# Prompt attention in head pairs: a pair every two blocks in place of a head every block

### Which function is being tuned?

```python
# MoBA, prompt: own block only, causal
s = jnp.einsum('bhqd,bhqnkd->bhqnk', qc, ks).astype(jnp.float32) * scale
s = jnp.where(mask, s, NEG_BIG)
p = jax.nn.softmax(s.reshape(B, H, qb, -1), axis=-1).reshape(s.shape)
o = jnp.einsum('bhqnk,bhqnkd->bhqd', p.astype(vs.dtype), vs)
# FoX
s = jnp.einsum('bhqd,bhkd->bhqk', qc, kh).astype(jnp.float32) * scale + ct[..., None] - c[:, :, None, :]
s = jnp.where(kpos[None, :] <= t[:, None], s, NEG_BIG)
p = jax.nn.softmax(s, axis=-1)
o = jnp.einsum('bhqk,bhkd->bhqd', p.astype(vh.dtype), vh)
```

### Which lines change?

Scores of a pair of heads are issued together in even blocks: for each tile of queries, the matmul of the even head (rows 0 to 63, into bank 5) and then that of the odd head (rows 64 to 127, into bank 6), then the bias matmuls of FoX heads. The probabilities of a pair are turned in the odd block that follows the next pair's scores, into the first 384 columns of the same two banks, after the next pair's scores have been read. The outputs of a pair are issued together, even head into the lower half of bank 7's partitions, odd head into the upper half. A pair's scores wait until the probabilities turned in these banks have been copied out. The mask, maxima, exponentials and copies of two heads are issued in odd blocks, the normalisations in even ones. The order of blocks, the work of the sample tokens and the recurrent heads stay. The eleventh head is alone in its pair.

```diff
--- before.py
+++ after.py
@@ -837,7 +837,7 @@
                     act.wait_ge(prompt_probs_turned, L * NH + n + 1)
                     if n >= 2:
                         act.wait_ge(prompt_out_ready, L * NH + n - 1)
-                    act.activation(probs_t[n % 2], PS[:, 6, 0:384], ACT.Copy).then_inc(prompt_probs_copied, 1)
+                    act.activation(probs_t[n % 2], PS[:, 5 + n % 2, 0:384], ACT.Copy).then_inc(prompt_probs_copied, 1)
 
                 def level_exp(l):
 
@@ -898,8 +898,9 @@
                         block_factors(q - 1)
                     if n == 2:
                         new_exp(q)
-                    if 1 <= i <= NH:
-                        prompt_exp(i - 1)
+                    if i % 2 == 1 and i <= NH:
+                        for h in range(i - 1, min(i + 1, NH)):
+                            prompt_exp(h)
                     if LEVEL0 - 1 <= i <= LEVEL0 + LEVELS - 1:
                         level_exp(i - LEVEL0 + 1)
                     if i == END0 - 2:
@@ -912,8 +913,9 @@
                         prompt_out_hi()
                     if n == 1 and q >= 1:
                         copy_weights(q - 1)
-                    if 3 <= i <= NH + 2:
-                        copy_probs(i - 3)
+                    if i % 2 == 1 and 3 <= i <= NH + 2:
+                        for h in range(i - 3, min(i - 1, NH)):
+                            copy_probs(h)
                 block_exp(BLOCKS - 1)
                 block_factors(DB - 1)
                 copy_weights(DB - 1)
@@ -1379,7 +1381,7 @@
                     dve.wait_ge(prompt_scores_ready, L * NH + h + 1)
                     if h >= 4:
                         dve.wait_ge(prompt_probs_turned, L * NH + h - 3)
-                    dve.tensor_tensor(probs[h % 4], PS[:, 5, 0:384], cst("causal"), ALU.add).then_inc(prompt_scores_read, 1)
+                    dve.tensor_tensor(probs[h % 4], PS[:, 5 + h % 2, 0:384], cst("causal"), ALU.add).then_inc(prompt_scores_read, 1)
 
                 def prompt_max(h):
 
@@ -1558,8 +1560,9 @@
                     q, n = divmod(i, NBLK)
                     if i >= 1:
                         block_stats(i - 1)
-                    if 1 <= i <= NH:
-                        prompt_mask(i - 1)
+                    if i % 2 == 1 and i <= NH:
+                        for h in range(i - 1, min(i + 1, NH)):
+                            prompt_mask(h)
                     if n == 0 and q >= 1:
                         gates(q - 1)
                     if i == LEVEL0 + 1:
@@ -1579,14 +1582,16 @@
                         sample_states()
                     if i + 1 < BLOCKS:
                         copy_keys(i + 1, 1)
-                    if i in (6, 8, 10, 12, 14, 15):
-                        copy_prompt_out((6, 8, 10, 12, 14, 15).index(i))
-                    if 1 <= i <= NH:
-                        prompt_max(i - 1)
+                    if i % 2 == 1 and 5 <= i <= NH + 4:
+                        copy_prompt_out((i - 5) // 2)
+                    if i % 2 == 1 and i <= NH:
+                        for h in range(i - 1, min(i + 1, NH)):
+                            prompt_max(h)
                     if n == 1 and q >= 1:
                         norms(q - 1)
-                    if 2 <= i <= NH + 1:
-                        prompt_norm(i - 2)
+                    if i % 2 == 0 and 2 <= i <= NH + 1:
+                        for h in range(i - 2, min(i, NH)):
+                            prompt_norm(h)
                     if LEVEL0 <= i <= LEVEL0 + 7:
                         level_factors(i - LEVEL0)
                     if LEVEL0 - 1 <= i <= LEVEL0 + LEVELS - 1:
@@ -1929,47 +1934,60 @@
                         last = te.transpose(PS[:, bank, ROWS * m:ROWS * m + ROWS], out_rows[:, 128 * m:128 * m + 128], ident[0:ROWS, 0:ROWS])
                     last.then_inc(outputs_turned, 1)
 
-                def prompt_scores(h):
-
-                    hf = h % 2
-                    r = slice(64 * hf, 64 * hf + 64)
-                    qt, kt = pt(T["qa"] + h // 2), pt(T["ka"] + h // 2)
-                    if h:
-                        te.wait_ge(prompt_scores_read, L * NH + h)
-                    for t in range(2):
-                        out = PS[:, 5, 128 * t:128 * t + 128 * (t + 1)]
-                        last = te.matmul(out, qt[r, 128 * t:128 * t + 128], kt[r, 0:128 * (t + 1)], start=True, stop=h < AH)
-                        if h >= AH:
-                            e = h - AH
-                            last = te.matmul(out, ident[0:BH, e:e + 1].to_broadcast([BH, 128]), ncn[:, 0:128 * (t + 1)], start=False, stop=True)
-                    last.then_inc(prompt_scores_ready, 1)
-
-                def turn_probs(n):
-
-                    te.wait_ge(prompt_probs_ready, L * 2 * NH + 2 * n + 2)
-                    if n == 0:
+                def pair_heads(p):
+
+                    return range(2 * p, min(2 * p + 2, NH))
+
+                def prompt_scores(p):
+
+                    if p == 0:
                         te.wait_ge(rows_copied_dve, L * 8 + 8)
                         te.wait_ge(rows_copied_act, L * 7 + 7)
-                        settle(te)
-                    if n:
-                        te.wait_ge(prompt_probs_copied, L * NH + n)
-                    for t in range(3):
-                        last = te.transpose(PS[:, 6, 128 * t:128 * t + 128], probs[n % 4][:, 128 * t:128 * t + 128], ident)
-                    last.then_inc(prompt_probs_turned, 1)
-
-                def prompt_out(n):
-
-                    pr, hf = divmod(n, 2)
-                    te.wait_ge(prompt_probs_copied, L * NH + n + 1)
-                    if pr and hf == 0:
-                        te.wait_ge(prompt_out_copied, L * 6 + pr)
+                    else:
+                        te.wait_ge(prompt_scores_read, L * NH + 2 * p)
+                    if p >= 2:
+                        te.wait_ge(prompt_probs_copied, L * NH + 2 * p - 2)
                     settle(te)
-                    g, c0 = (1, 64 * n) if n < AH else (3, 64 * (n - AH))
-                    c = 256 * (pr % 2)
-                    out = PS[64 * hf:64 * hf + 64, 7, c:c + SEQ]
-                    te.matmul(out, tok(0)[:, g * 384 + c0:g * 384 + c0 + 64], probs_t[n % 2][:, 0:256], start=True, stop=True)
-                    te.matmul(out[:, 128:256], tok(1)[:, g * 384 + c0:g * 384 + c0 + 64], probs_t[n % 2][:, 256:384], start=False, stop=True,
-                              skip_group_check=True).then_inc(prompt_out_ready, 1)
+                    for t in range(2):
+                        out = lambda h: PS[:, 5 + h % 2, 128 * t:128 * t + 128 * (t + 1)]
+                        for h in pair_heads(p):
+                            r = slice(64 * (h % 2), 64 * (h % 2) + 64)
+                            ins = te.matmul(out(h), pt(T["qa"] + p)[r, 128 * t:128 * t + 128], pt(T["ka"] + p)[r, 0:128 * (t + 1)], start=True, stop=h < AH)
+                            if t == 1 and h < AH:
+                                ins.then_inc(prompt_scores_ready, 1)
+                        for h in pair_heads(p):
+                            if h >= AH:
+                                ins = te.matmul(out(h), ident[0:BH, h - AH:h - AH + 1].to_broadcast([BH, 128]), ncn[:, 0:128 * (t + 1)], start=False, stop=True)
+                                if t == 1:
+                                    ins.then_inc(prompt_scores_ready, 1)
+
+                def turn_probs(p):
+
+                    heads = pair_heads(p)
+                    te.wait_ge(prompt_scores_read, L * NH + min(2 * p + 4, NH))
+                    for h in heads:
+                        te.wait_ge(prompt_probs_ready, L * 2 * NH + 2 * h + 2)
+                        for t in range(3):
+                            last = te.transpose(PS[:, 5 + h % 2, 128 * t:128 * t + 128], probs[h % 4][:, 128 * t:128 * t + 128], ident)
+                        last.then_inc(prompt_probs_turned, 1)
+
+                def prompt_out(p):
+
+                    heads = pair_heads(p)
+                    te.wait_ge(prompt_probs_copied, L * NH + heads[-1] + 1)
+                    if p >= 2:
+                        te.wait_ge(prompt_out_copied, L * 6 + p - 1)
+                    settle(te)
+                    c = 256 * (p % 2)
+                    sums = []
+                    for h in heads:
+                        at = 384 + 64 * h if h < AH else 3 * 384 + 64 * (h - AH)
+                        sums.append((PS[64 * (h % 2):64 * (h % 2) + 64, 7, c:c + SEQ], at, probs_t[h % 2]))
+                    for out, at, p_t in sums:
+                        te.matmul(out, tok(0)[:, at:at + 64], p_t[:, 0:256], start=True, stop=True)
+                    for out, at, p_t in sums:
+                        te.matmul(out[:, 128:256], tok(1)[:, at:at + 64], p_t[:, 256:384], start=False, stop=True,
+                                  skip_group_check=True).then_inc(prompt_out_ready, 1)
 
                 def products(n):
 
```

(12 more changed lines are left out.)

### Where does the old version spend its time?

The page is one execution under the profiler, slowest core; times in us unless marked ns, Lnnn a source line. Parts: engine busy times, 40 slices in busy tenths (PEclk is TensorE's granted clock), DMA queues, the critical chain, the costliest instruction groups (busy, mean ns, idle before and its releaser), DMA issues. The chain is left out here.

```text
span 1720.1 us, 35333 instructions
## 1 busy us (share of the span) xinstructions
PE 1608.1 (93%) x13333; PEld 1492.0 (87%) x13333; DVE 1059.7 (62%) x1800; ACT 666.5 (39%) x969; POOL 160.6 (9%) x329
## 2 busy tenths in 40 slices
PE   6999999979989689999999999999799887999998
PEld 6999999966666489999999999999567666999997
DVE  6666557646576476665566665666556755766654
ACT  4333332436453443333343333425554442433323
POOL 0000000022424200000000000000233431000000
PEclk9999999989999799999999999999898997999999
DMA  6544455556757444444444444554766773544444
GB/s 199 155 154 153 136 152 131 147 188 206 236 180 242 146 147 147 146 147 139 154 156 153 153 141 143 157 143 121 226 211 206 218 216 120 170 153 150 140 141 141
DMA packets 282107, 282.34 MB, mean 164 GB/s; under 512 B 42894, under 2 KB 270918, under 8 KB 281862
## 3 DMA queue, kind: packets, MB, share of 16 engines
q1 hardware_dynamic: 266210, 234.28, 44.8%
q0 software_dynamic: 14464, 46.48, 8.5%
q10 hardware_dynamic: 1316, 0.03, 0.1%
HBM read 274.34 MB, written 6.40 MB: 163 GB/s over the span
## 5 line engine op out<-in xcount | busy, mean ns | idle before, releaser
L1647 PE MATMUL PS<-xh,whi 128*128 128x320 f32 x1840 | 576.0, 313 | 12.7 <-DVE xl L965 7.0
L1647 PE MATMUL PS<-xl,whi 128*128 128x320 f32 x1840 | 569.2, 309 | 0.0
L1647 PE MATMUL PS<-xh,wlo 128*128 128x320 f32 x1840 | 569.2, 309 | 0.0
L644 ACT ACTIVATE whi<-raw 128x2048 fp32r<-128x2048 f32 (+2 forms) x181 | 331.1, 1829 | 571.5 <-PE PS L1647 566.9
L956 DVE TENSOR_TENSOR wlo<-raw,whi 128x2048 fp32r<-128x2048 f32 (+2 forms) x181 | 395.3, 2184 | 235.2 <-ACT whi L644 233.0
L1647 PEld LDWEIGHTS PS<-xh,whi 128*128 128x128 f32 x1840 | 346.1, 188 | 15.9 <-DVE wlo L956 10.1
L1647 PEld LDWEIGHTS PS<-xh,wlo 128*128 128x128 f32 x1840 | 346.1, 188 | 1.5
L1647 PEld LDWEIGHTS PS<-xl,whi 128*128 128x128 f32 x1840 | 345.9, 188 | 0.0
L1647 PE MATMUL PS<-hh,whi 128*128 128x320 f32 x704 | 217.7, 309 | 0.0
L1647 PE MATMUL PS<-hl,whi 128*128 128x320 f32 x704 | 217.5, 309 | 0.0
L1647 PE MATMUL PS<-hh,wlo 128*128 128x320 f32 x704 | 217.5, 309 | 0.0
(11 more groups left out here) (262 smaller groups left out, 1793.6 us busy)
## 6 DMA issues: line engine op xcount, KB each, us to landing
raw<-in_ffn_w_gate SPq DMA_DIRECT2D x45, 1024.0 KB
raw<-in_ffn_w_up SPq DMA_DIRECT2D x45, 1024.0 KB
raw<-in_ffn_w_down SPq DMA_DIRECT2D x32, 1024.0 KB
key_pages<-in_cache_moba_k SPq DMA_DIRECT2D x128, 192.0 KB, 2.8
value_pages<-in_cache_moba_v POOLq DMA_DIRECT2D x128, 192.0 KB, 3.2
raw<-in_w_in SPq DMA_DIRECT2D x46, 512.0 KB
key_pages<-in_cache_fox_k SPq DMA_DIRECT2D x128, 160.0 KB, 3.5
value_pages<-in_cache_fox_v POOLq DMA_DIRECT2D x128, 160.0 KB, 3.8
```

The source lines that it names most:

```text
L644: act.activation(whi[s][:, 0:nk, 0:w], raw[s][:, 0:nk, 0:w], ACT.Copy).then_inc(hi_done[s], 1)
L1647: last = te.matmul(out, w[wslot][r, kt, cols], x[r, at, :], start=start and n == 0 and m == 0, stop=stop and n == len(ktiles) - 1 and m == 2)
```

### How fast was the old version?

| what | before |
|---|---|
| median of 3 runs | 1723.29 us |
| profiled execution, own time | 1721.82 us |
| its span | 1720.1 us |
| TensorE matmul busy | 1608.1 us (93%) |
| VectorE busy | 1059.7 us (62%) |
| ScalarE busy | 666.5 us (39%) |
| GpSimd busy | 160.6 us (9%) |
| mean granted TensorE clock | 0.966 |
| matmuls of the prompt's scores, queries by keys (L1941), first and last start | 369.6 and 1280.4 us |

### What happened to the run time?

The edit hardly moved the run time (-0.36%).

The changed kernel takes 1718.22 us (median of 10 runs, 1713.61 to 1720.74), the kernel before 1723.37 us over 10 runs. The ratio is 0.9964, 95% interval 0.9951 to 0.9978: faster by 0.36%, about 6 us (5.2 us between the medians). The forecast was 1710 us, 13 us less. The profiled execution took 1720.74 us, span 1719.0 us; TensorE is busy 1596.4 us in it and was busy 1608.1 us before. It is the slowest of the ten and only 1.1 us faster than the profiled one before (1721.82 us), so what a single stretch gains in it must not be set equal to the gain of the whole.

A forecast was written before the change was run, and what follows sets the result against it. TensorE was taken to bound the stretch where the change acts: 9.4 us saved a layer, 19 in all, less 5 us of new waits, net 14 us, a little less for joints, giving 1710 us, range 1703 to 1719.

The forecast's parts named there:

- The mechanism: Prompt's attention on TensorE: paired heads' queries by keys and outputs overlap in array halves, saving 9.4 us a layer, 19 in all.
- One term: Prompt's scores on TensorE: pairing halves the query-by-key part, about 1.04 us a pair, five pairs a layer, 5.2 us.
- The price of the new wait: Next pair's scores wait for ScalarE's copies in two or three even blocks a layer: 0.8 to 1 us each, 5 in all.
- The way to slower that the forecast named: ScalarE and VectorE bursts delay pair scores and block scores 2.5 us in ten or so blocks: 25 against 19; slower 0.05.
- Overlap in halves: TensorE's row halves overlap in full, weight loads too: 0.09 us an instruction in alternating recurrent products, 0.21 in a first tile's query-by-key step.

### Why the gross gain was right and the net gain less than half of what was forecast

**What made the kernel faster: TensorE's queue for the prompt's attention got 19 us shorter, and the engine bounds these blocks.** In the two stretches from the first key pages to the first recurrent products its busy time fell from 163.0 to 144.2 us. A pair's queries by keys, and a pair's outputs, take what one head's took (0.42 against 0.41 us for the first tile of queries, 0.80 against 0.80 us). The forecast was 9.4 us a layer, 18.8 in all: 1.04 us a pair for the scores and 0.85 a pair for the outputs, bias matmuls and turning at their old cost. The mechanism was right; that the sum agrees to 0.1 us is luck. One term was too large: it gave every pair the saving of a FoX pair's queries by keys, and a MoBA head's scores took only 0.85 us before, so a MoBA pair saves 0.85. Two were left out: the bias matmuls (0.64 and 1.06 us a pair against 0.82 and 1.25) and the turning of probabilities, six transposes in a row (0.66 us a pair at 418.38 us, against 2 x 0.48). And the layers gave 10.5 and 8.4 us, at mean clocks that went from 0.95 to 0.96 and from 0.98 to 0.96.

**What took more than two thirds of it back: new waits, 13.1 us where 5 were forecast.** TensorE's idle time in these stretches rose from 2.9 to 15.9 us. That left 5.8 us in these stretches; the measured ratio of 0.9964 is about 6 us, though the one profiled execution, slow elsewhere, is only 1.1 us faster than the one before, so that the two figures agree so well is partly luck. The price of the new wait is the step that failed. It came to more than twice its price, and its place was wrong too: the forecast looked for it at the next pair's scores, waiting for the turned probabilities to be copied, and those scores waited for nothing. Most of the new waits (7.6 and 2.7 of the 13.1 us) are at the turning of the sample tokens' keys, a stream that the diff does not touch:

- 7.6 of the 13.1 us (9.5 against 1.9 before) are waits for one of the three PSUM banks that turned keys, turned weights, value sums and turned outputs take in a ring, to be freed by ScalarE's copy of turned weights, which now stands behind two heads' exponentials in odd blocks (a 1.37 us wait at 406.08 us), and by VectorE's copies of turned outputs behind two heads' maxima, the block statistics and the gates (1.58 us at 421.65). TensorE reaches the ring early there, since odd blocks hold only 0.7 to 0.8 us of prompt work. With these copies moved ahead of the doubled work, these waits vanished and the kernel took 1712.85 us, ratio 0.9913 (0.9886 to 0.9940). With the copies of weights alone moved it took 1715.76 us, 0.9936 (0.9917 to 0.9956), and its idle time was already 11.7 us, against 11.2 with all of them moved.
- 2.7 of them are more waits for key pages. Blocks that go faster need their pages sooner. With 0.58 of the 1.41 MB a block left out of the value loads the changed kernel took 1713.66 us, 0.9939 (0.9920 to 0.9957, an interval that overlaps the change's own 0.9951 to 0.9978), while its waits for key pages fell from 3.6 to 1.0 us and its idle time by 4.3 us. The kernel before with the same loads left out was at 1.0001 (0.9986 to 1.0017). So the bytes had not limited it, and came to matter through the change.
- 2.4 of them are stops inside the value sums, amid instructions that wait for no semaphore, and the kernel before has none. Each ends 1.2 to 1.6 us after a 16 KB packet of the kind "instruction" has landed, so TensorE seems to wait there for its own instructions (read from the timing; no run varied it). They are not waits for value pages: with the ring copies moved ahead and fewer value bytes together they came to 4.6 us, against 4.0 us with the copies moved alone.

They are in series behind each other: with the ring copies out of the way, the waits for key pages and for copies of keys and the stops inside the value sums rose from 6.2 to 11.0 us together, and only half of the 9.5 us showed as less idle time.

**Pairs with each head's matmuls issued whole are worth nothing.** With pairs kept but each head's matmuls issued whole, the kernel took 1727.79 us, 1.0015 (0.9996 to 1.0034). TensorE's busy time was 153.7 us there and its idle time 13.6 us. MoBA pairs and all outputs overlapped even so; the FoX pairs did not, at 4.16 us against 2.75 us when they alternate. So the schedule's waits eat up what MoBA pairs and outputs save, and the change is faster only with the alternation. It took 9.5 us off the busy time, of which the FoX pairs' scores explain 5.6; the mean clock was lower without it (0.93 and 0.94 against 0.96), and no row tells what that is worth. A schedule with no overlap at all was not run.

**The way to slower that the forecast named did not come, but it had the right engines.** It feared that bursts on VectorE and ScalarE would hold up each pair's scores and, through late copies of keys, the block scores, by 2.5 us in ten blocks, 25 us in all. Neither of these waited. The bursts held up the keys' turning instead, through late copies of weights and outputs, by 9.5 us in all, and 19 us of saved work outweighed them.

**Overlap in halves.** The forecast took from the recurrent products (0.09 us an instruction where alternating, 0.21 where alone) that two halves overlap in full, weight loads too. The traces bear it out. The Trainium skill says the same in "TensorEngine Tiling (Array Packing)", section Key Properties: different tiles can execute weight loads and matmuls in parallel. By the same section a change of tiling mode drains the engine; that would fit the FoX heads, where matmuls of 64 and of 5 rows take turns and do not overlap (2.07 us of scores a head, 4.16 us two in a row) until like ones are grouped (2.75 us two). The section PSUM Bottleneck of that page warns that tiling speeds up TensorE but not the emptying of PSUM; here 7.6 us of the gain went to waits for copies out of PSUM. The traces agree only in part, as it was not the copying engines' speed (ScalarE was busy 49.0 of 78.9 us in the stretch of layer 1) but the place of the copies in their order.

**What stays open.** The granted clock differs by stretch and profile (0.89 to 0.98 in these stretches; in the 130 us that follow in layer 1 it was 0.84 after the change and 0.90 before it, and the same instructions took 130.5 and 126.8 us; in layer 2 it was 0.87 and 0.85, and they took 127.0 and 128.6 us). With one profile of each kernel no row tells whether more waits cost clock or whether it is chance. Copies ahead and fewer bytes together gave no more (1712.74 us, 0.9914) than the copies alone, though idle time was 3.3 us lower; that was not settled. Why the stops inside the value sums came with the change, and why they are longer in some variants (0.9 us in all with each head's matmuls issued whole, 4.6 us with copies ahead and fewer bytes), was not settled either.

### What carries over to other kernels?

When work is bunched on the engine that bounds a stage, list what the other engines issue after the bunched part in the same block: a copy that frees a shared PSUM bank, standing behind it, holds up a stream that the change doesn't touch. Move such copies ahead of the doubled work in the same edit, then look at the loads, whose slack had been hidden by the old pace. For matmuls that use half of the array, put neighbours in different halves next to each other and group those of one tile shape; where all had one shape, plain adjacency was enough here (four instructions of one head, then four of the other) and no interleaving was needed. And where an idle time names no releaser, look whether the code waits at that place at all before it is put down to a load.

### What did the runs show of the hardware that was not expected?

- Two heads' matmuls in different halves overlap even when each head's four instructions are issued whole, one head after the other: 0.86 us for two MoBA heads' scores, 0.85 us for one alone in the kernel before, and 0.81 us for two heads' outputs, 0.80 for one.
- Matmuls of 5 rows between those of 64 rows end this: two FoX heads one after the other take 4.16 us, twice one head's 2.07; with like ones grouped they take 2.75 us.
- The same instructions took 81.63 us in layer 1 at a mean granted clock of 0.96 and 85.28 us in layer 2 at 0.92, so a stretch of one profile is not a measure of 3 us unless its clock stands beside it.
- TensorE stopped for up to 2.3 us amid the value sums of one page, where the code waits for nothing; each of the 17 such stops in the changed kernel and its variants ends 1.2 to 1.6 us after the end of a 16 KB packet of the kind "instruction".
